# A hybrid backbone's recurrent layers: chunks of 128 channels in a pipeline, with the residual kept out of SBUF meanwhile

### What is the reference?

```python
def _lru_direction(xf, w_a, b_a, w_x, b_x, lam, h0):
    r = jax.nn.sigmoid(_block_diag(xf, w_a, b_a))      # four blocks of 256x256
    ig = jax.nn.sigmoid(_block_diag(xf, w_x, b_x))
    log_a = -LRU_C * r * jax.nn.softplus(-lam.astype(F32))
    a = jnp.exp(log_a)
    bx = jnp.sqrt(-jnp.expm1(2.0 * log_a)) * (ig * xf)
    return _linear_scan(a, bx, h0.astype(F32))         # h = a * h + bx along the tokens

def _lru_mixer(h, w_in, conv_w, conv_b, w_a, b_a, w_x, b_x, lam, w_out, h0):
    gate_br, rec = jnp.split(h @ w_in, 2, axis=-1)     # 1024 -> 2 x 1024
    xf = _dwconv_centred(rec, conv_w, conv_b).astype(F32)   # 4 taps
    hs_f = _lru_direction(xf, w_a[0], b_a[0], w_x[0], b_x[0], lam[0], h0[:, 0])
    hs_b = jnp.flip(_lru_direction(jnp.flip(xf, 1), w_a[1], b_a[1], w_x[1], b_x[1], lam[1], h0[:, 1]), 1)
    final = jnp.stack([hs_f[:, -1], hs_b[:, 0]], axis=1)
    y = (hs_f + hs_b).astype(h.dtype) * jax.nn.gelu(gate_br, approximate=True)
    return y @ w_out, final

# in every layer i; m = silu(cond) @ w_mod[i] + b_mod[i] gives sh1, sc1, g1, sh2, sc2, g2
x = x + g1 * mixer(_rmsnorm(x) * (1 + sc1) + sh1)
x = x + g2 * _sq_relu_mlp(_rmsnorm(x) * (1 + sc2) + sh2, w_ff1[i], w_ff2[i])
```

### What does the change do?

- Chunks of 128 channels; TensorE makes the recurrent input two chunks ahead, between the gate products. Banks 0 to 3 hold it, banks 4 to 7 two pairs for gates and the GELU branch.
- The convolution reads PSUM: ScalarE makes one tap with the bias, VectorE adds three. No padded copy is kept.
- Both sigmoids become tanh(x/2), whose table also has exp; the factors of one half are folded into the decay's constants and the square root. ScalarE's functions read 1024 or 2048 elements.
- Scans run over all 2048 tokens, the backward one over reversed views.
- Buffers for this lie in `xT`. The residual is stored to DRAM behind layer 2 (layer 0 reads the input again) and loaded back for the output product.
- The output product sums all eight chunks in PSUM, after the last chunk; one add into the residual, and the next norm runs inside it. The barriers around these layers go.
- At the start only four modulation tiles come before the norm, the other eight during chunks 0 to 3; the input arrives in quarters of the tokens.

Cut to its core; the removed functions stand above.

```diff
 def weight_tiles():
 
-    tiles = [('mod', 0, cg) for cg in range(12)]
+    tiles = [('mod', 0, cg) for cg in range(4)]
     for l in range(LAYERS):
         if l % 3 == 0:
-            for n in range(4):
-                tiles += [('lin', l // 3, n), ('lax', l // 3, n), ('lout', l // 3, n)]
+            j = l // 3
+            tiles += [('lrec', j, 0), ('lgx', j, 0), ('lgx', j, 1)]
+            if l == 0:
+                tiles += [('mod', 0, cg) for cg in range(4, 8)]
+            tiles += [('lrec', j, 1)]
+            if l == 0:
+                tiles += [('mod', 0, 8), ('mod', 0, 9)]
+            tiles += [('lgx', j, 2)]
+            if l == 0:
+                tiles += [('mod', 0, 10), ('mod', 0, 11)]
+            tiles += [('lgx', j, 3), ('lout', j, 0), ('lout', j, 1)]
         elif l % 3 == 1:
             tiles += [('pw1', 0, g) for g in range(4)]
...
-        s_ldx, s_lds, s_sts = sem('ld_x'), sem('ld_smalls'), sem('st_state')
-        s_w = [sem('w_slot%d' % i) for i in range(4)]
+        s_ldx = [sem('ld_x%d' % i) for i in range(NTB)]
+        s_lds, s_sts, s_xst = sem('ld_smalls'), sem('st_state'), sem('st_x')
+        s_xbk = [sem('ld_back%d' % i) for i in range(NTB)]
+        s_w = [sem('w_slot%d' % i) for i in range(6)]
         s_stk = [sem('st_k%d' % i) for i in range(2)]
...
-        Cset = [scr[:, 12336:13360], scr[:, 13360:14384]]
+        yb = scr[:, 0:8192].bitcast(BF16).rearrange("p (c n) -> p c n", c=8)
+        ymod = [scr[:, 4096 + 2048 * i:6144 + 2048 * i].bitcast(BF16) for i in range(2)]
+        xf = [scr[:, 13312:15360], scr[:, 15360:17408], scr[:, 8192:10240]]
+        Gl = scr[:, 10240:12288]
+        xfb = [scr[:, 17408:18432].bitcast(BF16), wr[3][:, 0:2048], scr[:, 12288:13312].bitcast(BF16),
+               wr[3][:, 2048:4096]]
+        Al = [xT[:, i, :] for i in range(3)]
+        Bl = [xT[:, 3 + i, :] for i in range(3)]
+        Cl = [xT[:, 6 + i, :] for i in range(2)]
+        hx = h[:].rearrange("p c n -> p (c n)").bitcast(F32).rearrange("p (c n) -> p c n", c=8)
+        wtiles = wr + ymod
 
         zp = scr[:, 0:9152].bitcast(BF16).rearrange("p (c s w) -> p c s w", c=8, s=8)
...
+            def rec(l, k, tb):
+
+                kk = 8 * (l // 3) + k
+                wrc = wtile(('lrec', l // 3, k // 4))[:, 0:4096].rearrange("p (k n) -> p k n", k=8)
+                w.wait_ge(*tile_ready(TILE_AT['lrec', l // 3, k // 4]))
+                w.wait_ge(s_h, (8 * l + tb + 1) * 8)
+                bank = tb
+                if k == 0 and l:
+                    w.wait_ge(s_relu, n_f1(l - 1, NG - 1, NTB - 1, G - 1))
+                    w.wait_ge(s_fres, n_f2(l - 1, NG - 1, NTB - 1, NCH - 1))
+                elif k == 1:
+                    bank = 4 + tb
+                    w.wait_ge(s_mod, 1)
+                    if tb >= 2:
+                        w.wait_ge(s_rstd, 8 * l + 4)
+                elif k == 2:
+                    w.wait_ge(s_conv, 6 * (kk - 2) + 6)
+                elif k > 2:
+                    w.wait_ge(s_conv, 6 * (kk - 1) + 6)
+                    if l == 0 and k <= 6:
+                        w.wait_ge(s_modx, 2 * (k - 2))
+                for kc in range(NCH):
+                    mm = pe.matmul(ps[:, bank, :], wrc[:, kc, (k % 4) * 128:(k % 4 + 1) * 128],
+                                   h[:, kc, tb * TB:(tb + 1) * TB], start=(kc == 0), stop=(kc == NCH - 1))
+                mm.then_inc(s_rmm, 1)
+
+            def gate(l, k, e):
+
+                j, n, co = l // 3, k // 2, k % 2
+                kk = 8 * j + k
+                E = 10 * kk + e
+                wt = wtile(('lgx', j, n))
+                w.wait_ge(*tile_ready(TILE_AT['lgx', j, n]))
+                wg = wt[:, 0:2048].rearrange("p (k n) -> p k n", k=8)
+                wax = wt[:, 2048:4096].rearrange("p (k m n) -> p k m n", k=2, m=4)
+                if k == 0 and e < 2:
...
+                    w.wait_ge(s_conv, 6 * (kk + 1) + 6)
                 else:
...
+                    w.wait_ge(s_iev, E - 1)
+                b = 4 + 2 * (E % 2)
+                for t in range(2):
+                    tb = 2 * (e % 2) + t
+                    if e < 8:
+                        w.wait_ge(s_xfb, 8 * j + (k | 1) + 1)
+                        for kc in range(2):
+                            mm = pe.matmul(ps[:, b + t, :], wax[:, kc, e // 2, co * 128:(co + 1) * 128],
+                                           xfb[(kk - co + kc) % 4][:, tb * TB:(tb + 1) * TB],
+                                           start=(kc == 0), stop=(kc == 1))
+                    else:
+                        for kc in range(NCH):
+                            mm = pe.matmul(ps[:, b + t, :], wg[:, kc, co * 128:(co + 1) * 128],
+                                           h[:, kc, tb * TB:(tb + 1) * TB], start=(kc == 0), stop=(kc == NCH - 1))
+                mm.then_inc(s_imm, 1)
+
...
+            def lru(l):
+                j = l // 3
+                for tb in range(NTB):
+                    rec(l, 0, tb)
+                    if tb < 3:
+                        stat(2 * l, 29 + tb)
+                    rec(l, 1, tb)
+                for k in range(NCH):
+                    for e in range(8):
+                        gate(l, k, e)
+                        if e < 4 and k + 2 < NCH:
+                            rec(l, k + 2, e)
+                    if l == 0 and k < 4:
+                        mod_extra(k)
+                    gate(l, k, 8)
+                    gate(l, k, 9)
+                w.wait_ge(s_ly, 8 * j + 8)
+                for tb in range(NTB):
+                    for oc in range(NCH):
+                        q = tb * NCH + oc
+                        wo = wtile(('lout', j, oc // 4))[:, 0:4096].rearrange("p (k n) -> p k n", k=8)
+                        w.wait_ge(*tile_ready(TILE_AT['lout', j, oc // 4]))
+                        if q >= 3:
+                            w.wait_ge(s_lres, 32 * j + q - 2)
+                        for k in range(NCH):
+                            mm = pe.matmul(ps[:, 3 + q % 3, :], wo[:, k, (oc % 4) * 128:(oc % 4 + 1) * 128],
+                                           yb[:, k, tb * TB:(tb + 1) * TB], start=(k == 0), stop=(k == NCH - 1))
+                        mm.then_inc(s_lo, 1)
+                        if q >= LAG:
+                            stat(2 * l + 1, q - LAG)
 
...
+            def tap(l, k, half):
+
+                kk = 8 * (l // 3) + k
+                oc_ = SM_OFF['lru_cw'][0] + kk * 4 + 1
+                ob_ = SM_OFF['lru_cb'][0] + kk
+                w.wait_ge(s_rmm, 4 * (kk - k) + 4 * half + 4 if k < 2 else 4 * kk + 2 * half + 2)
+                if kk >= 3:
+                    w.wait_ge(s_bx, 2 * (kk - 3) + 2)
+                b = (4 if k == 1 else 0) + 2 * half
+                act.activation(out=xf[kk % 3][:, half * 1024:(half + 1) * 1024],
+                               in_=ps[:, b:b + 2, :].rearrange("p a n -> p (a n)"), func=AF.Identity,
+                               bias=sm[:, ob_:ob_ + 1], scale=sm[:, oc_:oc_ + 1]).then_inc(s_tap, 1)
+
+            def xf_cast(l, k):
+
+                kk = 8 * (l // 3) + k
+                w.wait_ge(s_conv, 6 * kk + 6)
+                if kk >= 4:
+                    w.wait_ge(s_imm, ((kk - 4) | 1) * 10 + 8)
+                act.activation(out=xfb[kk % 4], in_=xf[kk % 3], func=AF.Copy).then_inc(s_xfb, 1)
+
+            def tanh(l, k, e):
+
+                kk = 8 * (l // 3) + k
+                E = 10 * kk + e
+                d, g, half = e // 4, (e // 2) % 2, e % 2
+                u = 2 * kk + d
+                buf = (Bl if g else Al)[u % 3]
+                if u >= 3:
+                    if g == 0:
+                        w.wait_ge(s_scan, u - 2)
+                    else:
+                        w.wait_ge(s_sum if (u - 3) % 2 else s_ly, (u - 3) // 2 + 1)
+                if k == 0:
+                    w.wait_ge(s_tmp, 64 * l + 32)
+                    if l:
+                        w.wait_ge(s_xst, 16 * 32)
+                w.wait_ge(s_imm, E + 1)
+                b = 4 + 2 * (E % 2)
+                hi = 64 * g + (l // 3) * 16 + d * 8 + k
+                act.activation(out=buf[:, half * 1024:(half + 1) * 1024],
+                               in_=ps[:, b:b + 2, :].rearrange("p a n -> p (a n)"), func=AF.Tanh,
+                               bias=hb[:, hi:hi + 1], scale=0.5).then_inc(s_iev, 1)
+
+            def decay(l, k, d):
+
+                kk = 8 * (l // 3) + k
+                u = 2 * kk + d
+                idx = ((l // 3) * 2 + d) * 8 + k
+                w.wait_ge(s_iev, 10 * kk + 4 * d + 2)
+                if u >= 2:
+                    w.wait_ge(s_bc, 2 * (u - 2) + 2)
+                act.activation(out=Cl[u % 2], in_=Al[u % 3], func=AF.Exp, bias=cch[:, 1, idx:idx + 1],
+                               scale=cch[:, 1, idx:idx + 1]).then_inc(s_lexp, 1)
+                act.activation(out=Al[u % 3], in_=Al[u % 3], func=AF.Exp, bias=cch[:, 0, idx:idx + 1],
```

(241 more changed lines are left out.)

307 lines of the change are left out of this document (67 added, 240 removed).

### What does the profiler show before the change?

The page is one execution under the profiler, slowest core; times in us unless marked ns, Lnnn a source line. Parts: engine busy times, 40 slices in busy tenths (PEclk is TensorE's granted clock), DMA queues, the critical chain, the costliest instruction groups (busy, mean ns, idle before and its releaser), DMA issues.

```text
span 4438.1 us, 49738 instructions; the slowest of 8 cores (4433.8 to 4438.1 us)
## 1 busy us (share of the span) xinstructions
PE 3414.5 (77%) x16832; PEld 1466.1 (33%) x16832; DVE 2114.5 (48%) x3162; ACT 1907.7 (43%) x2589; POOL 197.2 (4%) x256
## 2 busy tenths in 40 slices
PE   0454554899989964799999998899984555459998
PEld 0111111344434421244443333344431111114443
DVE  0465665444444115544456666544454665554445
ACT  0657556411241134511157777511157557751115
POOL 1000000000000000000010100000000000000000
PEclk9676776999999986899999999999996767679999
DMA  9210012355410020245434444155420110012222
GB/s 194 28 19 10 10 19 29 45 73 74 55 23 1 1 38 0 35 71 76 68 47 78 85 88 81 29 76 76 67 29 0 19 19 10 10 30 39 39 39 77
DMA packets 201814, 200.38 MB, mean 45 GB/s; under 512 B 34400, under 2 KB 170720, under 8 KB 200544
## 3 DMA queue, kind: packets, MB, share of 16 engines
q0 software_dynamic: 174016, 163.07, 26.5%
q1 hardware_dynamic: 27552, 34.13, 2.3%
HBM read 334.94 MB, written 25.30 MB: 81 GB/s over the span
## 4 chain that ended last, share of the span: by engine, by line
PE 63%; ACT 18%; DVE 9%; issue 7%; DMA 2%; DVEq 0%; ACTq 0%; another core or an unknown queue 0%; POOL 0%; POOLq 0%; SPq 0%
PE ps L728 19%; PE ps L710 18%; PE ps L525 5%; ACT L769 4%; ACT scr L851 3%; PE ps L492 3%; PE ps L631 3%; DVE scr L1073 3%; PE ps L653 2%; DMA wr<-w_mod 2%; ACT scr L856 2%; ACT h L807 1%; ACT scr L787 1%; ACT scr L858 1%; PE ps L462 1%
## 5 line engine op out<-in xcount | busy, mean ns | idle before, releaser
L710 PE MATMUL ps<-h,wr 128*128 128x512 bf16 x4096 | 903.5, 381 | 37.8 <-ACT scr L982 37.4
L728 PE MATMUL ps<-scr,wr 128*128 128x512 bf16 x4096 | 907.9, 379 | 0.0
L982 ACT ACTIVATE scr<-ps 128x512 f32<-128x512 f32 x512 | 304.2, 595 | 1204.7 <-PE ps L710 1197.7
L1291 DVE TENSOR_TENSOR scr<-scr 128x512 bf16<-128x512 f32 x512 | 354.1, 692 | 566.5 <-ACT scr L982 566.5
L1301 DVE SCALAR_TENSOR_TENSOR xT<-ps,mod,xT 128x512 f32<-128x512 f32 x512 | 384.1, 750 | 458.8 <-PE ps L728 458.8
L710 PEld LDWEIGHTS ps<-h,wr 128*128 128x128 bf16 x4096 | 397.0, 98 | 530.5 <-issue 63.8
L728 PEld LDWEIGHTS ps<-scr,wr 128*128 128x128 bf16 x4096 | 398.8, 98 | 479.6
L475 PE MATMUL ps<-scr,wr 128*128 128x512 bf16 x512 | 194.7, 543 | 344.3 <-ACT scr L830 144.1
L769 ACT ACT_TABLE_LOAD x222 | 284.8, 1283 | 143.0 <-DMA smalls_sb<-smalls 38.4
L787 ACT ACTIVATE scr<-xT 128x512 bf16<-128x512 f32 x288 | 174.3, 620 | 283.6 <-DVEq L397 97.5
L964 ACT ACTIVATE scr<-ps 128x1024 bf16<-128x1024 f32 (+3 forms) x256 | 218.2, 853 | 118.3 <-DVE ps L1259 67.0
(11 more groups left out here) (117 smaller groups left out, 3158.2 us busy)
## 6 DMA issues: line engine op xcount, KB each, us to landing
wr<-w_ff POOLq DMA_DIRECT2D x64, 1024.0 KB, 10.8
wr<-w_mod POOLq DMA_DIRECT2D x48, 1024.0 KB, 16.5
xT<-xin SPq DMA_DIRECT2D x8, 1024.0 KB, 19.4
wr<-lru_w_in POOLq DMA_DIRECT2D x16, 512.0 KB, 9.5
scr<-fbias POOLq DMA_DIRECT2D x16, 512.0 KB, 6.7
k_out<-wr SPq DMA_DIRECT2D x32, 256.0 KB, 2.3
v_out<-wr SPq DMA_DIRECT2D x32, 256.0 KB, 2.9
y_out<-scr SPq DMA_DIRECT2D x32, 256.0 KB, 2.4
```

Of the source, the lines that this page charges most:

```text
L710: mm = pe.matmul(ps[:, (v - 1) % 3, :], w1[:, k, (c % 4) * 128:(c % 4 + 1) * 128], h[:, k, tb * TB:(tb + 1) * TB], start=(k == 0), stop=(k ...
L728: mm = pe.matmul(ps[:, 3 + (v - 1) % 3, :], w2[:, k % 4, oc * 128:(oc + 1) * 128], hid[:, k, tb * TB:(tb + 1) * TB], start=(k == 0), stop= ...
L982: act.activation(out=rl[(v - 1) % 2], in_=ps[:, (v - 1) % 3, :], func=AF.Relu).then_inc(s_relu, 1)
L1291: dve.tensor_tensor(out=hid[:, c, tb * TB:(tb + 1) * TB], in0=r, in1=r, op=ALU.mult).then_inc(s_hid, 1)
```

### What were the times without the change?

| | |
|---|---|
| time, median of 3 runs | 4439.89 us (4439.36 to 4440.41) |
| profiled execution, its own time | 4439.94 us |
| span of the slowest core in it | 4438.1 us (cores 4433.8 to 4438.1) |
| TensorE busy | 3414.5 us, 77% |
| VectorE busy | 2114.5 us, 48% |
| ScalarE busy | 1907.7 us, 43% |
| mean granted clock of TensorE | 0.885 of full speed |
| table loads of ScalarE | 222, 284.8 us |

### What did the forecast say?

The prediction took a ring of waits, with no engine full, to bound the recurrent layers. From 4440 us it took 486 for two layers and 75 for the start, and added 5 for an entry: 3885 us, range 3790 to 3985.

### What happened to the run time?

The kernel now needs 12.3% less time.

The changed kernel takes 3895.35 us against 4439.9 us: 0.877 of the time before, 95% interval 0.876 to 0.878, or 544.5 us less. Its profiled execution has a span of 3894.3 us on core 5. All times here are of executions in which no die ran at a lower clock than the other.

The account below looks back on a forecast made before the run.

Parts of the forecast that it names:

- A chunk of 38 us: Recurrent layers: each chunk of 128 channels takes 38 us, so 304 us a layer instead of 591.
- imperfect hiding: Chunk pipeline: no engine's work hides the others' perfectly, so 38 us against ScalarE's 31 to 34 and VectorE's 32.
- The ring: Recurrent layers before the change: no engine is full and a ring of waits binds the kernel, 147.8 us a block.
- The output product at 1.94 us a group: Recurrent layers' output product: 32 groups of nine matmuls, 62 us, with the separate norm of about 48 us gone.
- the tail: End of the norm run inside the output product: 10 us added to each recurrent layer.
- Layer by layer: Each recurrent layer: 591 + 48 us against 304 + 62 + 10 + 20, 243 us saved, 486 for two.
- The start, 75 us: Kernel start: four modulation tiles and x's first quarter let the modulation start near 40 instead of 115 us, 75 less.
- The entry into layer 3, 5 us lost: Entry of the second recurrent layer: it loses perhaps 5 us.
- The sum: Whole kernel: 4440 - 486 - 75 + 5 = 3884 us, predicted as 3885.
- The residual's way out of SBUF and back: Recurrent layers: reloading the residual hides behind the output product.
- The way to slower, 75 us a chunk in one chain: Recurrent layers: half-clock TensorE, long scans, full buffers make one chain, 600 us a layer; about 4510 us; slower's chance 0.02.

### Why was the prediction right, and what of it was off?

The change made the kernel 544.5 us faster, 3895.35 against 4439.9 us, where 3885 was forecast.

**The main cause.** A chunk of 128 channels in the recurrent layers takes 35.8 us (37.5 in layer 3) where it took 65.0 beside its share of the output product. Two things do it. Chunks overlap: with the gates of a chunk held until the chunk before was done, a chunk took 51.2 us and the kernel 4093, so the overlap of gates is worth 198 us. And the path through one chunk is shorter, 51.2 against 65.0 us. The kernel with held gates is still 347 us below the old one; by an estimate from these runs and traces 221 of that are the shorter path (13.8 us for each of 16 chunks), 52 the start, 55 the norm inside the output product and 19 the output product itself. ScalarE's table loads were measured apart: with 13 loads a chunk again instead of 3 the kernel took 4073 us, 178 more, and with tanh alone, put into the old kernel, 64 loads less gave 70 us. These gains overlap a little: undone all at once, the held gates, the loads and the norm cost 389 us and not 431.

**A chunk of 38 us, from 31 to 34 us of ScalarE, 32 of VectorE and imperfect hiding.** Right. The work is 30.3 and 30.8 us, the period 35.8 and 37.5, and the last two chunks of a layer, which have no later input to make, took 30.6 and 29.0 in layer 0. What was added to the busy time for imperfect hiding was a guess without a row, and it came out close. The one wait left to ScalarE is at a chunk's head, for gate products while TensorE mixes gate and input products: 5.4 us a chunk in layer 0, 7.1 in layer 3. What the prediction didn't say is which engine sets the pace. The extra table loads did: with 12.8 us of them the period went from 35.83 to 47.77 us, so hardly any went into idle time, and VectorE's waits for ScalarE rose from 4.5 to 16.2 us. The ring goes through ScalarE and, where ScalarE waits, TensorE. VectorE's work, the larger number, has slack.

**The output product at 1.94 us a group with the norm inside, and no separate norm.** Right in mechanism and in pace, measured at 1.94 us. With the norm behind the product again the kernel took 3951 us, 28 us a layer more. The forecast took 48 us for the separate norm and gave back 10 for the tail and about 7 for statistics, which leaves 31. Its parts were off: in the old kernel 36.4 us of the norm stood bare (756.3 to 792.7 us), and the tail costs nothing, as the feed-forward part starts as soon as the last output product ends (493.9 us).

**Layer by layer.** 243 us were forecast for each, and 246.5 and 241.0 came. That is closer than the terms were. From where a block begins, 8.4 us ahead of the first convolution, to the feed-forward part the old layer took 627 us and was put at 639; over the same stretch the new one took 381 and was put at 396 (316 against 324 for the chunks with filling and draining, 64.9 against 72 for the output product with the tail). Both terms were too long, by 12 and 15 us, and the errors cancelled.

**The start, 75 us.** This is the step that failed: 52.2 us came. The sum let the first norm start near 40 us, with all behind it as before. The modulation was ready at 53.0 where it had come at 115.4, so 62.5 us less. From there to the first convolution it took 68.5 us instead of 58.3, since the third quarter of x wasn't there, a stop of 10.3 us. Sending x without the hold that makes this quarter wait for the fourth modulation tile removed the stop and moved the modulation to 64.6 us, and the kernel took 3896.6. By an estimate four modulation tiles and a quarter of x, 6.3 MB, would have been there by 34 us at the 186 GB/s measured; but 9.9 MB moved in these 53 us, the second quarter of x among them, and the rest of x had to follow before the norm could end.

**The entry into layer 3, 5 us lost.** Right, some 3 us. From VectorE's first instruction of layer 3's norm (3279.47 us before, 2977.72 after) to the first convolution it was 58.4 us and is 61.9.

**A gain that nothing had forecast.** Each feed-forward part behind a recurrent layer is some 4 us shorter. From the start of its first group of matmuls to that of the eighth it was 19.5 us and is 15.8; with the norm put behind the output product again it was 19.5. The very first group took 3.51 us in the old kernel, behind a norm in which TensorE was mostly idle, and takes 1.89 now. So this comes with the norm inside. It covers the loss at the entry, which is why the stretch from one feed-forward part to layer 3 changed by 0.5 us only.

**The sum.** The whole is 10 us off, and the start alone was 23 us off. The layers and the 9 us that the other two items brought beyond the forecast made up for about half. That part is luck.

**The residual's way out of SBUF and back.** It hides, as forecast: the adds of the output product read what was loaded back and wait for TensorE alone, 1.19 us each at the steady pace.

**The way to slower, 75 us a chunk in one chain.** It didn't come. Even with the overlap of gates, the saved loads and the norm inside all undone at once a chunk takes 59 us and the kernel 4284. The 156 us from there to the old time are 52 us of start, some 19 of the output product and 85 us that weren't isolated. In the old trace 32.6 us at the head of each block of 256 channels go to input, convolution and cast while no gate runs; making these two chunks ahead is the likely reason, and not shown.

**Of the table loads.** The page "ScalarE: Activation LUTs" of the Trainium skill says, under "Table sets: the hidden batching unit", that exp and tanh share a set; this case's old kernel with tanh has 158 loads instead of 222, which agrees. The same page, under "What ACT_TABLE_LOAD costs", gives about 1283 ns for a load and another 1380 for a drain at every switch, 2.66 us. The first figure agrees with the trace, 1283 ns. The second is not seen here, in the old kernel's ScalarE:

```profile
356.49 2.42 ACT L851 ACTIVATE scr<-ps,smalls_sb 128x512 f32<-128x512 f32 x4
358.98 1.28 ACT L769 ACT_TABLE_LOAD   x1
360.28 1.15 ACT L856 ACTIVATE scr<-scr,cch 128x1024 f32<-128x1024 f32 x1
```

The load starts 0.07 us behind the last sigmoid and the exp 0.02 us behind the load. And 64 real switches less gave 70 us, or 82 without the 12 us by which the exp functions became slower with their new bias, 1.28 us each. The measurement decides.

### What carries over to other kernels?

When no engine is full, an engine's work and waits add up to the period whatever the engine, so the sum doesn't tell which one sets the pace. Look at whom each engine waits for, then add a known time to one of them and see how much of it the period takes: here 11.9 of 12.8 us. Shorten the path through one piece (functions that share a table, longer instructions, nothing serial inside) as well as overlapping pieces; here the shorter path gave 13.8 us a chunk and the overlap of gates 15.3. Compare like with like when a part of the work moves elsewhere. At a start that loads much, count the bytes needed by the end of the stretch, since changing their order only moves the wait.

### What did the runs show of the hardware that was not expected?

- TensorE's clock was the lower the more the same work was spread: about 160 matmuls a period had a granted clock of 0.81 in a period of 35.8 us, 0.75 in 47.8 and 0.73 in 51.2. With gates held until the chunk before was done, TensorE stood idle for 13.8 us; behind that eight input matmuls took 3.36 us, and 1.73 us a little later, the two levels of the clock (1.2 and 2.4 GHz). The slow ones added 2.6 us to each chunk beyond the wait.
- A table load of a set that is already held costs as much as a real one: with ten of them added to every chunk each took 1283 ns, as did the three real ones beside them.
- A scan of 2048 elements takes 4.48 us, whether it runs forward or over reversed views (L1212 and L1215), 0.22 us less than two halves (2.35 us each).
- An exp of 1024 elements took 1148 ns with an operand from SBUF as its scale alone, and 1241 ns with one as its bias too (the old kernel, and the same with tanh).
